# One filler unit of the projection moved from the score phase of block 7 to that of block 3

**Profile.** One profiled execution on the slowest core, in us unless ns is written; L12 is line 12 of the kernel. 1 busy time (PEld: TensorE's weight loads), 2 busy tenths in 40 slices (PEclk: granted clock), 3 DMA queues, 4 the chain that ended last, 5 costly groups with the idle time before them and its releaser, 6 DMA issues.

```text
span 1557.0 us, 29963 instructions; the slowest of 8 cores (1547.1 to 1557.0 us)
## 1 busy us (share of the span) xinstructions
PE 1485.2 (95%) x10866; PEld 859.6 (55%) x10866; DVE 830.0 (53%) x1417; ACT 753.8 (48%) x1232; POOL 158.8 (10%) x344
## 2 busy tenths in 40 slices
PE   4899989999998999999999999999999999999997
PEld 2566656666644444545433566554666666666443
DVE  2787740004777689696969999145201233222334
ACT  2766632220165898899999975773121100000212
POOL 1233331100010000000000001000001111110000
PEclk9999999999989999999999999999999999999999
DMA  7988834563225221212121212901444787673442
GB/s 154 294 257 254 250 79 83 96 107 56 42 45 98 51 55 33 51 37 46 33 51 40 44 29 47 226 15 28 94 69 83 142 158 140 142 156 82 169 162 109
DMA packets 47583, 159.81 MB, mean 103 GB/s; under 512 B 6585, under 2 KB 14796, under 8 KB 41167
## 3 DMA queue, kind: packets, MB, share of 16 engines
q0 software_dynamic: 28032, 89.68, 31.2%
q1 hardware_dynamic: 19410, 68.23, 13.4%
HBM read 198.22 MB, written 30.43 MB: 147 GB/s over the span
## 4 chain that ended last, share of the span: by engine, by line
PE 91%; ACT 3%; issue 3%; DMA 1%; DVE 1%; POOL 0%; DVEq 0%; ACTq 0%; POOLq 0%
PE psall L908 36%; PE psall L1014 8%; PE psall L948 8%; PE psall L776 7%; PE psall L1261 6%; PE psall L1117 4%; PE psall L1098 4%; PE psall L1099 4%; PE psall L1179 4%; PE psall L967 3%; PE psall L777 2%; PE psall L748 2%; DMA arena<-wkvki 1%; ACT arena L1377 1%; PE psall L841 0%
## 5 line engine op out<-in xcount | busy, mean ns | idle before, releaser
L908 PE MATMUL psall<-arena 128*128 128x352 bf16 x3792 | 584.8, 311 | 2.4 <-DVE arena L1648 1.7
L908 PEld LDWEIGHTS psall<-arena 128*128 128x128 bf16 x3792 | 363.8, 98 | 179.5 <-issue 3.5
L1883 DVE TENSOR_SCALAR_CACHE_REDUCE arena<-arena 128x512 uint8<-128x512 f32 (+7 forms) x128 | 334.1, 2610 | 10.0 <-DVE arena L1887 0.5
L1377 ACT ACTIVATE arena<-psall 128x1024 bf16<-128x1024 f32 x288 | 284.3, 1033 | 26.1 <-PE psall L948 23.3
L948 PE MATMUL psall<-arena 128*128 128x512 bf16 x576 | 172.2, 383 | 13.4 <-ACT arena L1377 11.2
L1395 ACT ACTIVATE arena<-psall 128x512 bf16<-128x512 f32 x288 | 169.7, 597 | 22.4 <-PE psall L1099 5.5
L1014 PE MATMUL psall<-arena 128*128 128x352 bf16 (+1 forms) x816 | 161.6, 311 | 0.0
L776 PE MATMUL psall<-arena 128*128 128x512 bf16 x512 | 144.6, 382 | 13.9 <-ACT arena L1315 7.3
L1117 PEld LDWEIGHTS psall<-arena 128*128 128x128 bf16 x1152 | 86.0, 97 | 73.0 <-issue 11.5
L1117 PE MATMUL psall<-arena 128*128 128x129 bf16 x1152 | 111.7, 219 | 3.1 <-ACT arena L1395 2.0
L1518 ACT ACTIVATE arena<-psall 128x352 f32<-128x352 f32 (+1 forms) x48 | 18.4, 456 | 197.9 <-PE psall L908 197.9
(11 more groups left out here) (296 smaller groups left out, 1353.8 us busy)
## 6 DMA issues: line engine op xcount, KB each, us to landing
arena<-x_all SPq DMA_DIRECT2D x40, 1024.0 KB, 7.7
arena<-wfm POOLq DMA_DIRECT2D x80, 512.0 KB, 6.1
arena<-spill_g SPq DMA_DIRECT2D x16, 512.5 KB, 7.8
arena<-wout POOLq DMA_DIRECT2D x16, 512.0 KB, 8.1
y_own<-arena POOLq DMA_DIRECT2D x8, 1024.0 KB, 4.2
spill_g<-arena SPq DMA_DIRECT2D x40, 176.0 KB, 3.3
knew<-arena POOLq DMA_DIRECT2D x32, 128.0 KB, 5.5
vnew<-arena POOLq DMA_DIRECT2D x32, 128.0 KB, 6.3
```

Source lines behind the costliest of these rows:

```text
L908: ins = pe.matmul(ps[banks[t]][:, 0:SPL[t + 1] - SPL[t]], lhsT=w_c, rhs=src_c[:, SPL[t]:SPL[t + 1]], start=first, stop=last)
L1377: act.activation(out=Rb[n % 4], in_=psall[:, pa * 512:(pa + 2) * 512], func=AF.Relu).then_inc(idx_act.sem, idx_act.up(n))
L1883: v = done(dve.tensor_scalar(out=jnk3[:, 0:span], in0=accs[i % 2][:, 0:span], scalar1=t, scalar2=0.5 - TOPK, op0=ALU.is_ge, op1=ALU.add, a ...
```

**Starting point.**

| what | value |
|---|---|
| time, median of 3 (lowest, highest) | 1554.79 us (1553.69, 1556.64) |
| the profiled execution: its own time | 1558.09 us |
| the profiled execution: span of its slowest core | 1557.0 us (all cores: 1547.1 to 1557.0) |
| mean granted TensorE clock of the cores | 0.984 to 0.992 |
| TensorE busy on the slowest core | 1485.2 us, 95% |
| VectorE, ScalarE, GpSimd busy | 830.0, 753.8, 158.8 us |
| chain that ended last: TensorE, ScalarE | 91%, 3% |

**Task.**

```python
h = rmsnorm(x) @ w_in                      # q, k, v, q_idx, w_idx, k_idx, z_a, u, v_b, z_b, g_a, g_b
s = einsum('bthd,bsd->bths', q_idx, k_idx) # 16 indexer heads of 128
score = einsum('bths,bth->bts', relu(s), w_idx)
idx = top_k(where(key <= query, score, -inf), 256)
o_a = softmax(q @ k[idx]) @ v[idx]         # 8 heads, 2 kv heads
o_b = gelu(u) * (tril(W_s) @ layernorm(gelu(v_b)) + b)
mix = sigmoid(g_a) * ((o_a * silu(z_a)) @ w_proj_a) + sigmoid(g_b) * ((o_b * silu(z_b)) @ w_proj_b)
y = rmsnorm(x + mix @ w_out)
```

**Modification.** The list of filler units per score phase changes. Block 3 gets three units in place of two, block 7 two in place of three; the sum stays 18, so `mid_unit` and `tail_unit` stay as they are. `first_unit` of blocks 4 to 7 grows by one, so the blocks between do the same number of units, each one further on in the order. The change is the one line; `steps_at`, which spreads the units, is shown for reading it.

```diff
-    units = [0, 1, 2, 2, 3, 3, 3, 3]
+    units = [0, 1, 2, 3, 3, 3, 3, 2]
     EARLY = 2
     first_unit = [0] + [EARLY * (i > 1) + sum(units[:i]) for i in range(1, OWN)]
```

**After the run.** Change in run time: +0.35%.

The changed kernel took 1560.59 us (median of 6 runs, 1559.27 to 1561.83), the kernel before 1555.72 us beside it (median of 6). One of those six, at 1605.93 us, is a slow run, 3% above the others, whose median is 1554.79 us, and the ratios here are of fast runs only. The ratio is 1.0035 with a 95% interval of 1.0026 to 1.0045, so 4.0 to 7.0 us slower. The profiled execution took 1559.69 us, with spans from 1554.0 to 1558.6 us.

The account below looks back on a forecast made before the run. The prediction took TensorE to limit score phase 3 once it holds the unit, and ScalarE phase 7. Its terms, +6.7 and -1.5, gave +5.2 us, so 1560.0 us, 0.33% slower, range 1557.3 to 1562.5.

Parts of the forecast that it names:

- What the destination costs: Score phase 3: TensorE, with 0.65 us idle, takes in the 7.05 us unit; phase grows 6.7 us to about 41.5.
- Who sets the pace of phase 7: Score phase 7: ScalarE, busy 66.18 of 67.34 us, sets the pace; TensorE has room, its matmuls waiting for PSUM.
- What phase 7 gives back: Score phase 7: only ScalarE's three copies and what hangs on them come off, about 1.5 us.
- the reserve that VectorE might keep part of it: Score phase 7: VectorE's threshold search, busy 63.30 of 67.34 us, may keep back part of the 1.5 us gain.
- The sum: Whole kernel: +6.7 - 1.5 = +5.2 us, all on the path that sets the end; 1560.0 us, 0.33% slower.
- The other way out: TensorE held phase 7, gives back most of 7.05 us; about 1554.5 us, no change; chance 0.13 for within 0.2%.
- Clock: Score-phase stretches: the granted clock is 1.00 in all of them and was expected not to change.

**Why the prediction was right in size, and where a step missed.**

- **What the destination costs.** The moved unit is 48 matmuls that take TensorE 7.05 us where they run alone. I expected score phase 3, which took it in, to grow by that less the 0.65 us in which TensorE was idle, and wrote 6.7 us; but 7.05 - 0.65 is 6.4. It grew by 6.73 us, on nearly every core. The idle time was not used: it lies in the first pairs of the phase, where no filler is laid, and it is 0.65 us before and after (TensorE busy for 34.25 of 34.90, then 41.06 of 41.71 us). What the unit did use up is 0.24 us by which score matmuls had begun later than the matmul ahead of them required (core 4; none of it is left after), and 7.05 - 0.24 is the 6.81 us by which TensorE's busy time grew. That 6.7, which my own terms don't give, met 6.73 is luck. The mechanism held: with 45 filler matmuls left out evenly over the phase of the changed kernel, and every copy kept, the stretch from phase 3 to phase 4 fell from 61.38 to 55.08 us, against 54.65 before the change. This is the main cause of the outcome: phase 3 was already at TensorE's pace, and one more unit lengthened it by nearly all of its own time.
- **Who sets the pace of phase 7.** I said ScalarE, and the runs bear it out. From the first to the last Relu of the phase ScalarE was busy for 67.21 of 68.38 us. With 6.6 us of TensorE's matmuls taken out of phase 7, and VectorE's search for block 6 shortened so that it could hide nothing, the stretch from score phase 6 to the last third of the middle unit fell by 0.2 to 0.35 us. The profile nevertheless has TensorE busy for 65.31 of the 68.38 us. The Trainium skill ("Perfetto Trace Analysis", Identifying the Most-Contended Engine) says that matmul busy time is no good measure of how close TensorE is to roofline; this pair of numbers agrees.
- **What phase 7 gives back: the step that failed.** I took "about 1.5 us" off the time for ScalarE's three copies, which carry the thirds of the unit out of PSUM, with the reserve that VectorE might keep part of it. The gain was there: phase 7 itself became 1.28 us shorter, and the middle unit, the filler between attention 5 and 6, started 1.50 us earlier (1.6 on most cores). But VectorE kept all of it. TensorE then waited 1.46 us for VectorE's normalisation of attention 5, and the stretch from phase 6 to the last third of the middle unit stayed at 166.54 us, against 166.56 before. With VectorE's counting passes for block 6 cut from 3,584 to 3,072 columns, the changed kernel took 164.94 us for it; the same cut on the kernel before left it at 166.42 to 166.56. Before the change VectorE's signal reached TensorE at most 0.04 us before it was needed, so the term should have been next to nothing, not 1.5 us.
- **The sum.** The stretches gave +6.8 us, where I had +5.2: the 6.7 of phase 3, 0.1 whose cause is open, and nothing from phase 7. The whole kernel was 4.0 to 7.0 us slower, which holds both; that the medians came out 4.9 us apart, near the forecast, is luck and no support for the term that was wrong.
- **The other way out** that I had named was that TensorE held phase 7 and would give back most of the 7 us. Leaving out 45 of a unit's 48 matmuls gave 0.35 us at most.
- **Clock.** I expected no change of the granted clock, and it is 1.00 in the windows of score phases 2 to 7, before and after.

What no run explains is why the stretch from phase 5 to phase 6 takes 81.56 us and not 81.46. It takes 81.56 to 81.67 us on every core of the changed kernel and of the three kernels made from it by shortening the search or leaving out matmuls in phase 3, and 81.47 us or less on every core where phase 5 does the same units as before.

**What to carry to other kernels.**

Filler work is free only in a phase in which another engine sets the pace of each single step. Moving it out of such a phase returned next to nothing of its TensorE time here (0.2 to 0.35 of 6.6 us), and into a phase that is already at TensorE's pace it cost nearly its whole time (6.7 of 7.05 us); read the destination first, and see where in it the idle time lies. A third place lay between: the same unit put into score phase 6 and not into phase 3 cost 4.8 us, where a sum of matmul times over the phase had promised 1.5 to 3. The room was the 2.0 us that TensorE's score matmuls began late there, and the unit used it up.

Before a gain is booked, look at the next point where engines meet. A chain of another engine that ends level with the one you shorten causes no wait in the profile before, and takes everything after. To see it, compare the time of the signal with the time of its use, and take off what the signal itself takes: 0.15 us between VectorE and TensorE here, which looked like time to spare and was not.

**What the runs showed that I had not expected.**

The same 45 matmuls, left out of phase 3, gave back 6.3 us when they were spread over all pairs (a pair is two score matmuls and their Relu) and 2.9 us when they came from one stretch of about ten. The kernel has little between the two engines to even this out: scores pass from TensorE to ScalarE through two pairs of banks of PSUM, the memory that TensorE writes to. In the 11 us where the filler was gone ScalarE was busy for 10.50 us, and TensorE waited for it five times, 2.0 us in all.

The score phases repeat closely: all 8 cores of a kernel agree on each of these stretches within 0.2 us, mostly within 0.05, while the rest of the kernel varies by up to 6 us from core to core. So differences of 1.5 us, too small for the total time, can be read from stretches.
